# Two span buffers for the HGRN heads, and an earlier order of their stages

### What is the reference?

```
def hgrn2_mixer(q, f_logit, i, g, lb, norm_g):
    log_f = jnp.log(lbf + (1.0 - lbf) * jax.nn.sigmoid(f_logit))
    k = -jnp.expm1(log_f)
    bc = jnp.cumsum(chunked(log_f), axis=3)
    def step(state, inp):
        qq, kk, vv, bb = inp
        decay = jnp.exp(jnp.where(causal, bb_t - bb_s, -jnp.inf))
        scores = jnp.einsum("bhtk,bhsk,bhtsk->bhts", qq, kk, decay)
        out = scores @ vv + (qq * jnp.exp(bb)) @ state
        ...
    o = o * lax.rsqrt(jnp.mean(o * o, axis=-1) + RMS_EPS)
    return (o * norm_g) * silu(g)
```

### What was edited?

The first pair's span gets a place of its own: q and k of the FoX and retention mixers become one tile, `four`, whose 2048 columns hold the span of heads 0 and 1 once those mixers are done with them. The span of heads 2 and 3 stays in `big`. The second exponents move from unit 24 to unit 19, their exponential from 25 to 20, the second span from 26 to 22, behind near 0. The wide and near stages of the second pair move from units 27 to 30 to units 25 to 28, and the last stages up by one unit. The first two wide stages don't wait for the second exponential and the second span.

```diff
     put(18, "hgrn_exponents", 0)
     put(19, "branch_turn", 1)
     put(19, "hgrn_exp", 0)
+    put(19, "hgrn_exponents", 1)
     put(20, "hgrn_span", 0)
-    for t in range(NT):
-        put(21 + 2 * t, "hgrn_wide", t)
-        put(22 + 2 * t, "hgrn_near", t)
-    put(24, "hgrn_exponents", 1)
-    put(25, "hgrn_exp", 1)
-    put(26, "hgrn_span", 1)
-    for t in range(NT):
-        put(27 + 2 * t, "hgrn_wide", NT + t)
-        put(28 + 2 * t, "hgrn_near", NT + t)
-    put(31, "hgrn_last", 0)
-    put(31, "hgrn_square", 0)
-    put(32, "hgrn_sqrt", 0)
-    put(32, "hgrn_norm", 0)
+    put(20, "hgrn_exp", 1)
+    for i in range(2 * NT):
+        put(21 + 2 * i, "hgrn_wide", i)
+        put(22 + 2 * i, "hgrn_near", i)
+        if i == 0:
+            put(22, "hgrn_span", 1)
+    put(30, "hgrn_last", 0)
+    put(30, "hgrn_square", 0)
+    put(31, "hgrn_sqrt", 0)
+    put(31, "hgrn_norm", 0)
     put(32, "branch_turn", 0)
...
+         ("hgrn_wide", 0): ("hgrn_exp",), ("hgrn_wide", 1): ("hgrn_span",)}
...
-        fq = sbm("fq", [P, 2, SEQ])
-        fk = sbm("fk", [P, 2, SEQ])
-        rq = sbm("rq", [P, 2, SEQ])
-        rk = sbm("rk", [P, 2, SEQ])
+        four = sbm("four", [P, 2048])
+        fq, fk, rq, rk = (four[:, i * 512:(i + 1) * 512].rearrange("p (c n) -> p c n", c=2) for i in range(4))
...
-        span = big[:, 0:2048].rearrange("p (l n) -> p l n", l=8)
+        spans = [t[:, 0:2048].rearrange("p (l n) -> p l n", l=8) for t in (four, big)]
...
-                while i and ORDER[i - 1][0] in APART.get(key[0], ()):
+                apart = APART.get(key[0], ()) + APART.get((key[0], key[2]), ())
+                while i and ORDER[i - 1][0] in apart:
...
                 elif name == "hgrn_exponents":
                     c = arg
-                    if c == 0:
-                        dve.wait_ge(stage_psum, base[("fox_last", layer, 0)][0] + 1)
-                    else:
-                        dve.wait_ge(stage_psum, base[("hgrn_near", layer, 1)][0] + 1)
+                    span = spans[c]
+                    dve.wait_ge(stage_psum, base[("fox_last" if c else "fox_pair", layer, 0 if c else 1)][0] + 1)
```

More of the change, by code:

```diff
@@ L176 @@
          "ret_pair": ("fox_log", "fox_ln"), "ret_last": ("fox_decay",),
-         "fox_pair": ("ret_square", "ret_sqrt", "ret_norm")}
+         "fox_pair": ("ret_square", "ret_sqrt", "ret_norm"),
+         ("hgrn_wide", 0): ("hgrn_exp",), ("hgrn_wide", 1): ("hgrn_span",)}
 PLANS = [mixer_plan(layer) for layer in range(DEPTH)]
@@ L1324, in stage @@
                     act_e.wait_ge(dve_step, base[("hgrn_exponents", layer, arg)][2] + 14)
-                    done(act_e.activation(span[:, :, :].rearrange("p l n -> p (l n)"),
-                                          span[:, :, :].rearrange("p l n -> p (l n)"), ACT.Exp))
+                    flat = (four, big)[arg][:, 0:2048]
+                    done(act_e.activation(flat, flat, ACT.Exp))
                 elif name == "branch_turn":
```

### What did one profiled run look like?

One profiled execution on the slowest core, in us unless ns is written; L12 is line 12 of the kernel. 1 busy time (PEld: TensorE's weight loads), 2 busy tenths in 40 slices (PEclk: granted clock), 3 DMA queues, 4 the chain that ended last, 5 costly groups with the idle time before them and its releaser, 6 DMA issues.

```text
span 1749.1 us, 24821 instructions
## 1 busy us (share of the span) xinstructions
PE 1727.0 (99%) x8488; PEld 1413.9 (81%) x8488; DVE 1358.7 (78%) x1251; ACT 1106.0 (63%) x961; POOL 134.8 (8%) x100
## 2 busy tenths in 40 slices
PE   9999999999999999999999999999999999999997
PEld 8987778888899877788878888888888888788776
DVE  6768955444467688688888888888888888888996
ACT  5664454434345644577777777777777777777775
POOL 2001110000000011210000000000000000000251
PEclk9999999999999999999999999999999999999999
DMA  9554546555536444589999999999999999999993
GB/s 321 191 162 129 178 158 202 177 184 186 185 120 200 152 145 148 178 308 377 358 361 374 370 368 362 366 380 362 361 382 366 355 378 361 363 376 365 394 368 120
DMA packets 211488, 489.25 MB, mean 280 GB/s; under 512 B 8798, under 2 KB 13022, under 8 KB 211312
## 3 DMA queue, kind: packets, MB, share of 16 engines
q1 hardware_dynamic: 206864, 474.10, 76.4%
q0 software_dynamic: 4576, 14.49, 2.4%
HBM read 482.52 MB, written 7.86 MB: 280 GB/s over the span
## 4 chain that ended last, share of the span: by engine, by line
PE 92%; DVE 3%; issue 2%; ACT 1%; DVEq 0%; ACTq 0%
PE PB L652 22%; PE PB L654 21%; PE PB L653 21%; PE MB L652 7%; PE MB L654 7%; PE MB L653 7%; PE PB L1026 2%; DVE w_lo L1545 1%; PE MB L838 1%; PE MB L814 0%; PE MB L1091 0%; PE MB L745 0%; PE MB L747 0%; PE MB L746 0%; DVE big L1816 0%
## 5 line engine op out<-in xcount | busy, mean ns | idle before, releaser
L1545 DVE TENSOR_TENSOR w_lo<-raw,w_hi 128x2048 fp32r<-128x2048 f32 x452 | 1029.1, 2293 | 245.5 <-ACT w_hi L1181 241.3
L1181 ACT ACTIVATE w_hi<-raw 128x2048 fp32r<-128x2048 f32 x452 | 859.0, 1901 | 210.1 <-PE PB L654 190.6
L652 PE MATMUL PB<-w_hi,e_hi 128*128 128x512 f32 x896 | 356.3, 398 | 0.0
L653 PE MATMUL PB<-w_lo,e_hi 128*128 128x512 f32 x896 | 354.1, 395 | 0.0
L654 PE MATMUL PB<-w_hi,e_lo 128*128 128x512 f32 x896 | 354.1, 395 | 0.0
L652 PE MATMUL PB<-w_hi,hT_hi 128*128 128x512 f32 (+2 forms) x608 | 233.7, 384 | 1.2 <-DVE w_lo L1545 1.2
L654 PE MATMUL PB<-w_hi,hT_lo 128*128 128x512 f32 (+2 forms) x608 | 229.7, 378 | 0.0
L653 PE MATMUL PB<-w_lo,hT_hi 128*128 128x512 f32 (+2 forms) x608 | 229.4, 377 | 0.0
L652 PE MATMUL MB<-w_hi,aT_hi 128*128 128x512 f32 x560 | 226.5, 405 | 0.0
L654 PE MATMUL MB<-w_hi,aT_lo 128*128 128x512 f32 x560 | 221.0, 395 | 0.0
L653 PE MATMUL MB<-w_lo,aT_hi 128*128 128x512 f32 x560 | 220.9, 395 | 0.0
(11 more groups left out here) (317 smaller groups left out, 1560.9 us busy)
## 6 DMA issues: line engine op xcount, KB each, us to landing
raw<-in_moe_w_gate SPq DMA_DIRECT2D x112, 1024.0 KB, 7.3
raw<-in_moe_w_up SPq DMA_DIRECT2D x112, 1024.0 KB, 7.4
raw<-in_moe_w_down SPq DMA_DIRECT2D x112, 1024.0 KB, 7.3
raw<-in_w_in SPq DMA_DIRECT2D x50, 1024.0 KB, 5.2
raw<-in_ffn_w_gate SPq DMA_DIRECT2D x14, 1024.0 KB, 5.0
raw<-in_ffn_w_up SPq DMA_DIRECT2D x14, 1024.0 KB, 5.1
raw<-in_ffn_w_down SPq DMA_DIRECT2D x14, 1024.0 KB, 5.0
raw<-in_w_branch SPq DMA_DIRECT2D x8, 1024.0 KB, 4.9
```

Source lines behind the costliest of these rows:

```text
L652: pe.matmul(out, lhs[0], rhs[0], start=first, stop=False)
L653: pe.matmul(out, lhs[0], rhs[1], start=False, stop=False)
L1181: act_e.activation(w_hi[slot_of(u)][:, 0:n], raw[u % RAW][:, 0:n], ACT.Copy).then_inc(hi_made, 1)
L1545: v.tensor_tensor(w_lo[slot_of(u)][:, 0:n], raw[u % RAW][:, 0:n], w_hi[slot_of(u)][:, 0:n].bitcast(F32), ALU.subtract).then_inc(lo_made, 1)
```

### What were the times without the change?

| what | us |
|---|---|
| median of three runs (lowest, highest) | 1753.91 (1750.47, 1754.81) |
| the profiled execution, its own time | 1750.88 |
| its span | 1749.1 |
| TensorE busy, of the span | 1727.0 |
| VectorE busy, of the span | 1358.7 |
| ScalarE busy, of the span | 1106.0 |
| TensorE busy, 104 to 196 us (92 us, layer 0) | 90.17 |
| VectorE busy, 143 to 168 us (25 us, units 21 to 24 of layer 0) | 7.39 + 8.12 + 7.84 = 23.35 |
| VectorE idle ahead of the conversion that starts at 133.51 us (it waits for ScalarE) | 4.21 |

### What did the forecast say?

The prediction took TensorE to bound the kernel. Per layer, 1.7 us of waits removed and 2.5 us added gave +0.8 us, +1.6 us in two layers, hence 1755 us, range 1749.5 to 1759.5.

### Did it help?

The edit hardly moved the run time (+0.26%).

The changed kernel takes 1756.36 us (median of 20 runs, 1754.27 to 1758.21); the kernel before, run beside it, 1751.12 us (1749.33 to 1754.81). The ratio is 1.0026, 95% interval 1.002 to 1.0033: about 5 us slower, where 1.6 us were forecast.

A forecast was written before the change was run, and what follows sets the result against it.

The forecast's parts named there:

- TensorE bounds the kernel here: Around layer 0's first mixer TensorE is busy 90.17 of 92 us at full clock; other engines' work counts where it waits.
- The 0.5 us wait for split weights: At the second pair of heads, TensorE's wait for split weights behind the second exponents goes away: 0.5 us a mixer layer.
- the 1.2 us wait at the wide stage: At the values product opening unit 27's wide stage, TensorE's wait while VectorE writes the second span goes away: 1.2 us.
- The new waits: TensorE waits for near 1 at unit 25's wide stage, some 2.3 us, and 0.2 us more ahead of near 1.
- Near 1 was to end near 169.5 us: On VectorE the second span, 3.24 us, now in unit 22, delays near 1's end from 167.05 to near 169.5 us.
- the sum was idle time alone: Per mixer layer, -1.7 us of removed waits plus 2.5 us of new ones gives +0.8 us.
- The strongest way to a slower time: Late near 1 drags the gate products and conversions behind it; TensorE waits 4 us more a layer, 1762 us.
- within 0.3%: Whole kernel: a time within 0.3% of before, chance 0.88; faster by over 0.3% 0.04, slower 0.08.
- the same sum of +1.6 us: Over two layers, removed and new waits of TensorE add up to +1.6 us, no difference that matters.

### Why was the prediction right in its range and too low in its size?

**The main cause.** The change makes TensorE wait 2.27 us in each of the two layers for VectorE, at the second pair's wide stage in unit 25, and behind that wait its granted clock falls to the lower level (1.2 GHz) for some microseconds. From VectorE's first exponents to the merged branches (the mixer stretch) a layer takes 2.15 and 3.73 us longer than before. With 1.95 us of the wait filled by products of zeros, and all else as in the changed kernel, the clock stayed at 1.00 and the two mixer stretches became 1.47 and 3.01 us shorter, which is the cost of the low clock; the 0.68 and 0.72 us that are left are the longer wait itself; the kernel then took 1751.92 us, ratio 1.0003 to the kernel before (0.9994 to 1.0013), where the changed kernel took 1756.36 us (ratio 1.0026).

**TensorE bounds the kernel here, and work that moves on other engines counts only where TensorE waits: held.** What the four table loads that ScalarE is spared (957 instructions for 961, 1.28 us each) are worth was not tried by itself; the waits of TensorE that went away come to 3.4 of the 4.2 us of the next paragraph.

**The 0.5 us wait for split weights and the 1.2 us wait at the wide stage go away: held.** With the second pair's stages put back in their old units, so that only the early exponents and the early span were left of the change, neither wait was there and the kernel took 1747.13 us, 4.2 us under the 1751.36 us beside it; 3.4 us had been read from the waits. The two mixer stretches fell by 1.97 and 1.93 us where the waits, less the new one near 1, come to 1.5 us. A part of the rest is likely that a wait costs a little more than its idle time: in the kernel before, the first product behind the 0.5 us wait stands in the chain with 0.47 us and the later ones with 0.24. That was not tested by itself.

**The new waits, at the wide stage in unit 25 and at near 1, the last stage of the first pair: held.** 2.3 us were forecast in unit 25 and 2.27 us measured (the forecast's own figures, 169.5 - 166.9 less the 0.2 us ahead of near 1, give 2.4); 0.2 us ahead of near 1, and 0.15 us measured. Near 1 was to end near 169.5 us and ended at 168.57, of which 0.79 us is that this execution ran earlier by so much. A gain of 1.7 us a layer against 2.4 us of new waits makes the 0.7 us a layer that the kernel with the partly filled wait shows.

**The step that failed: the sum was idle time alone, with the clock taken to stay at the full level it had before.** The prediction named the full granted clock as a fact of the stretch and priced the longer wait as 2.3 us of idle time and no more. The term it lacked is 1.5 us in layer 0 and 3.0 us in layer 1. It could not be read from the profile before, where the clock stayed at 1.00 behind a wait of 1.22 us; but that merging the idle time into one longer wait might take the clock down was a rival to be priced, and it wasn't. Forecast for the mixer stretches were +0.8 us a layer, measured +2.15 and +3.73.

The Trainium skill, on the page TensorE: Matmul & The Clock Gate, in the section on HAM oscillation, counts the cost of a low clock as the time spent there times one minus the ratio of the two clocks, that is one half. The traces agree within about 0.4 us: by the granted clock of the windows the low level lasted 3.4 us in layer 0 and 6.8 us in layer 1, half of which is 1.7 and 3.4 us, and filling the wait in part gave back 1.47 and 3.01 us.

**The strongest way to a slower time, 1762 us, by conversions that fall behind: did not come.** In the changed kernel no product waits in either mixer stretch for a `w_lo` conversion, VectorE's low part of a weight unit.

**The range, 1749.5 to 1759.5 us, held the 1756.36 us**, and so did "within 0.3%" by the median ratio, though the interval of 1.002 to 1.0033 reaches past it. That the forecast of 1755 us came within 1.4 us is in part luck: it was built on 1753.91 us, the median of three runs, while the median of twenty is 1751.12. From there the same sum of +1.6 us gives 1752.7, and 3.6 us are missing, the clock above all.

### What carries over to other kernels?

Where TensorE is always busy, price a wait that grows twice: as idle time, and as what follows if the clock falls behind it. Two short waits (0.5 and 1.2 us) were cheaper than the one of 2.27 us and the small one of 0.15 us that replaced them, by 0.7 us in idle time and by 1.5 to 3.0 us in clock. And when a stage is prepared earlier to remove a wait, try it first with its consumer left where it is: the early preparation alone was worth 4.2 us here, and pulling the consumer forward by two units turned that into a loss of 5 us.

### What did the runs show of the hardware?

- The granted clock stayed at 1.00 behind a wait of 1.22 us and fell behind waits of 2.27 and 2.28 us, ahead of which TensorE had been busy at the full clock. It was still 1.00 in the window in which the wait ended and fell after that, while TensorE was working again (0.57 from 170 to 174 us; 0.50 to 0.69 from 658 to 666 us). The 1.22 us are no safe length: they come from one profiled execution, and in the kernels with the filled wait the clock also fell once in the routing of layer 1, with only 0.35 us of idle time ahead (1.7 us not granted), where the other three kernels, with the same wait, stayed at 1.00.
- The same kernel, the same wait, and twice the cost in layer 1: 3.0 us against 1.5. Why the low level lasted longer there was not tried and stays open.
- Products of zeros in the wait kept the clock at 1.00 in both mixers (1.95 us of them with 0.55 us idle, or 3.96 us with none). A float32 product of 128 columns is two instructions of about 0.12 us each here (34 for the 17 products), so 17 of them took 3.96 us, and overfilling the wait cost 1.2 us a layer.
